# Moving the two rotary steps and the first head pair's scores ahead of the output projection

**Profiler page.** The page is one execution under the profiler, slowest core; times in us unless marked ns, Lnnn a source line. Parts: engine busy times, 40 slices in busy tenths (PEclk is TensorE's granted clock), DMA queues, the critical chain, the costliest instruction groups (busy, mean ns, idle before and its releaser), DMA issues.

```text
span 2097.3 us, 29342 instructions
## 1 busy us (share of the span) xinstructions
PE 2083.6 (99%) x11460; PEld 1792.0 (85%) x11460; DVE 1508.3 (72%) x1998; ACT 1058.3 (50%) x1529; POOL 21.8 (1%) x41
## 2 busy tenths in 40 slices
PE   9999999999999999999999999999999999999998
PEld 8888888888888888888888887888888888888887
DVE  6869676889889888898766766587555565556555
ACT  6655555554444334444456666565433444344443
POOL 0000000000000000000000000000000000000000
PEclk9999999999999999999999999999999999999999
DMA  8787334889889999889765525465555555555543
GB/s 335 276 311 274 109 131 171 302 310 337 324 314 337 370 370 359 328 337 337 297 255 188 197 77 201 171 231 184 198 192 190 193 188 197 187 197 182 200 183 120
DMA packets 74968, 506.40 MB, mean 241 GB/s; under 512 B 8730, under 2 KB 9226, under 8 KB 16976
## 3 DMA queue, kind: packets, MB, share of 16 engines
q1 hardware_dynamic: 70992, 488.67, 63.4%
q0 software_dynamic: 3120, 15.07, 2.0%
q10 hardware_dynamic: 720, 0.79, 0.1%
HBM read 501.79 MB, written 2.18 MB: 240 GB/s over the span
## 4 chain that ended last, share of the span: by engine, by line
PE 95%; DVE 2%; ACT 1%; issue 0%; DMA 0%; SPq 0%; DVEq 0%; ACTq 0%
PE region L1181 40%; PE region L1115 30%; PE region L1119 16%; PE region L1170 2%; PE bank L1278 1%; PE region L1171 1%; PE bank L1227 1%; PE bank L1237 1%; PE bank L1154 1%; DVE m_WLO L1948 1%; PE bank L1291 1%; ACT m_WHI L1561 1%; ACT m_SP L1641 0%; PE bank L1206 0%; DMA m_RAW<-in_nsa_w_in 0%
## 5 line engine op out<-in xcount | busy, mean ns | idle before, releaser
L1948 DVE TENSOR_TENSOR m_WLO<-m_RAW,m_WHI 128x1024 fp32r<-128x1024 f32 (+3 forms) x729 | 867.0, 1204 | 448.5 <-ACT m_WHI L1561 415.2
L1561 ACT ACTIVATE m_WHI<-m_RAW 128x1024 fp32r<-128x1024 f32 (+3 forms) x729 | 751.4, 1042 | 660.2 <-PE region L1181 305.2
L1181 PE MATMUL region<-m_WHI,m_HL 128*128 128x512 f32 x1152 | 359.9, 394 | 0.2 <-issue 0.2
L1115 PE MATMUL region<-m_HL,m_WHI 128*128 128x512 f32 x1472 | 357.4, 393 | 0.0
L1115 PE MATMUL region<-m_H,m_WHI 128*128 128x512 f32 x1376 | 328.7, 391 | 0.0
L1115 PEld LDWEIGHTS region<-m_HL,m_WHI 128*128 128x128 f32 x1472 | 269.5, 188 | 52.0 <-issue 0.3
L1115 PEld LDWEIGHTS region<-m_H,m_WHI 128*128 128x128 f32 x1376 | 252.9, 188 | 48.8
L1181 PEld LDWEIGHTS region<-m_WHI,m_HL 128*128 128x128 f32 x1152 | 212.9, 188 | 43.9 <-issue 1.3
L1984 DVE CUSTOM_DVE_ANT_0 m_RAW<-m_RAW,m_CROW,m_consts 128x2048 f32<-128x2048 f32 x96 | 225.1, 2345 | 0.0
L1181 PE MATMUL region<-m_WLO,m_HL 128*128 128x512 f32 x576 | 224.6, 390 | 0.0
L1181 PE MATMUL region<-m_WHI,m_HIDL 128*128 128x512 f32 (+1 forms) x512 | 198.3, 387 | 0.0
(11 more groups left out here) (338 smaller groups left out, 1734.2 us busy)
## 6 DMA issues: line engine op xcount, KB each, us to landing
m_RAW<-in_w_ff SPq DMA_DIRECT2D x124, 1024.0 KB, 4.8
m_RAW<-in_w_mod SPq DMA_DIRECT2D x96, 1024.0 KB, 6.6
m_RAW<-in_ffn_w_in SPq DMA_DIRECT2D x88, 1024.0 KB, 6.5
m_RAW<-in_ffn_w_out SPq DMA_DIRECT2D x44, 1024.0 KB, 6.9
m_RAW<-in_nsa_w_in SPq DMA_DIRECT2D x36, 1024.0 KB, 5.6
m_RAW<-in_nsa_w_out SPq DMA_DIRECT2D x16, 1024.0 KB, 5.0
m_RAW<-in_w_out SPq DMA_DIRECT2D x16, 1024.0 KB, 5.0
m_RAW<-in_w_first SPq DMA_DIRECT2D x8, 1024.0 KB, 6.5
```

Of the source, the lines that this page charges most:

```text
L1115: mm = e.matmul(region[s["reg"]][:, b, :], hi[:, i, c:c + 128], both[:, k + a + i, :, :].rearrange("p a s -> p (a s)"), start=k + a + i == ...
L1181: mm = e.matmul(o, lhs, rhs, start=start and i == 0, stop=fin and i == 2, skip_group_check=True)
L1561: e.activation(WHI[u % 4][:, 0:(z - a) * ncol], raw[:, a * ncol:z * ncol], ACT.Copy).then_inc(a_hi, 1)
L1948: e.tensor_tensor(WLO[u % 4][:, 0:m], raw[:, a * ncol:z * ncol], WHI[u % 4][:, 0:m].bitcast(F32), ALU.subtract).then_inc(v_lo, 1)
```

**Old kernel.**

| what | value |
|---|---|
| time, median of 3 | 2098.69 us |
| profiled execution, own time | 2099.12 us |
| profiled execution, span | 2097.3 us |
| granted TensorE clock, mean | 0.999 |
| TensorE (PE) busy | 2083.6 us, 99% |
| VectorE (DVE) busy | 1508.3 us, 72% |
| ScalarE (ACT) busy | 1058.3 us, 50% |
| GpSimd (POOL) busy | 21.8 us, 1% |
| chain that ended last, share on PE | 95% |

**Task.**

```python
q_b = jnp.einsum('bsr,rf->bsf', c_q, w_uq[l]).reshape(B, S, MLA_HEADS, MLA_QK_DIM)
q_nope = q_b[..., :MLA_NOPE_DIM]
q_rope = rope(q_b[..., MLA_NOPE_DIM:], positions)
kv_b = jnp.einsum('bsr,rf->bsf', c_kv, w_ukv[l]).reshape(B, S, MLA_HEADS, MLA_NOPE_DIM + MLA_V_DIM)
k_nope = kv_b[..., :MLA_NOPE_DIM]
v_b = kv_b[..., MLA_NOPE_DIM:]
...
s = (jnp.einsum('bqhd,bkhd->bhqk', qn_i, k_nope)
     + jnp.einsum('bqhd,bkd->bhqk', qr_i, k_rope)).astype(jnp.float32) * scale
s = jnp.where(causal[None, None], s, -jnp.inf)
p = jax.nn.softmax(s, axis=-1)
return jnp.einsum('bhqk,bkhd->bqhd', p.astype(v.dtype), v)
...
x = x + g1 * jnp.einsum('bsm,md->bsd', mix, w_out[l])
```

**Modification.** In the plan alone. Before, the two `rope` steps and the first `scores` were steps of the deque, taken up among the first weight tiles of `out2`. Now `rope` 0 stands directly behind the first slab of `ukv`; the deque is filled ahead of the fourth slab, at whose tick its first step (`scores` and `soft1` of unit 24) is taken; and `rope` 1 stands directly behind that.

```diff
@@ attention(), the scores step @@
-            if at + i == 24 and i < n:
-                side.extend([lambda: put("rope", 0), None, None, s1])
-            elif at + i == 25 and i < n:
-                side.extend([s1, lambda: put("rope", 1)])
-            else:
-                side.append(s1)
+            side.append(s1)
@@ make_plan(), the end @@
     run(*uq)
     drain()
-    run(*ukv)
+    run(ukv[0])
+    put("rope", 0)
+    run(*ukv[1:3])
+    attention(16, 8, 12, True, "h5", 8)
+    st["rate"] = 1
+    run(ukv[3])
+    put("rope", 1)
     st["rate"] = 1.5
-    attention(16, 8, 12, True, "h5", 8)
     run(out2[0], out2[1])
     run(out2[2], out2[3])
```

**Forecast.** The prediction took TensorE, busy for 99% of the span, to bound this stretch. Its terms summed as 2098.7 - 0.8 + 2.0 + 0.4 = 2100.3 us, with a range of 2097.4 to 2102.6 us.

**Outcome.** New time over old: 1.0012, so close to no change.

| | before | changed |
|---|---|---|
| time, median of 22 runs each | 2098.67 us | 2101.09 us |
| lowest to highest | 2098.05 to 2102.74 us | 2099.69 to 2104.75 us |
| profiled execution, own time | 2099.12 us | 2101.11 us |
| profiled execution, span | 2097.3 us | 2099.3 us |
| granted TensorE clock, mean | 0.999 | 0.998 |

The ratio is 1.0012, with a 95% interval from 1.0006 to 1.0017: 2.4 us slower, clear of the noise and inside the 0.2% that the prediction called no change.

The account below looks back on a forecast made before the run.

Parts of the forecast that it names:

- the 0.2% that the prediction called no change: Whole kernel: a time within 0.2% of 2098.7 us counts as the same, chance 0.88; faster 0.05, slower 0.07.
- +2.0 us for this step: First rotation ahead of the second key eviction on VectorE: eviction and fourth slab come about 2.0 us later on TensorE.
- 0.8 us from the third pair's scores: Third head pair's rotary scores on TensorE: their wait for the second rotation goes, -0.8 us.
- VectorE's wait for the exponentials: Softmax on VectorE: the moved second rotation should fall into this wait; no time set down for it.
- the +0.4 us for the second pair's maxima: Third pair's scores: no slack behind these maxima, with first maxima queued behind a key eviction and a split; estimated +0.4 us.
- That the change could gain little: Whole kernel: all TensorE waits here together are 1.8 us, so a gain over 0.2% has nothing to come from.

**Why the prediction was right, and where it was not.**

The main cause of the 2.4 us is the place of the first rotation. Its three VectorE operations stand ahead of the second key eviction, the fourth slab of the key and value expansion shares a PSUM region with the slab of that eviction, and TensorE waited 2.3 us for it instead of 0.4. With the rotation cut to 8 of 256 tokens in the same place, the kernel was 0.3 us slower than before and not 2.4; with three such operations put there in the kernel before and nothing else changed, it was 2.7 us slower. The prediction counted +2.0 us for this step by the rotation's length; the trace has +1.92.

The gain was sized about right. The prediction took 0.8 us from the third pair's scores, which had waited for the second rotation. That wait is gone, and with the second rotation alone moved and all steps kept at their distances the kernel took 2097.71 us, 0.9 us less than before; the interval of that ratio just includes no change. The second rotation did fall into VectorE's wait for the exponentials, as predicted.

The step that failed is the +0.4 us for the second pair's maxima, which were to hold up the third pair's scores. It took the end of VectorE's negation of the maxima, 1288.02 us in the kernel before, for what releases those scores; but they had started at 1287.96 already. What they wait for is that the second pair's scores have been copied out of the two PSUM banks, and that ended at 1287.80. In the changed kernel this copy ended at 1284.80 + 0.35 = 1285.15 us and the scores started at 1286.07, with 0.9 us to spare: nothing was added here, and the 0.2 us that they had waited before went too. Two other costs stood in its place:

- Transposes that wait for ScalarE's copies, 0.7 us by the changed kernel's waits. The old rotation steps had been spacers in the deque; without them two transposes that share a PSUM bank came to stand with no weight tile between them. This is larger than it looks: with the second rotation moved out of the deque and nothing else changed the kernel was 1.9 us slower, and an empty step in its place made it 0.9 us faster than before. In the changed kernel with the short first rotation, two empty steps behind the second pair's scores made it 1.3 us faster, and the transposes no longer waited.
- TensorE's clock behind the pause. The first pair's eight score products took 2.76 us against 1.47 for the second pair's, at a granted clock of 0.50. With the pause filled by 16 products the mean clock was 0.999 in all 11 executions, against nine of 22 without them, so it is the pause that brings the lower clock. What that costs is settled only within bounds. The profiled rows give about 1.5 us; the 13 executions of the changed kernel with a mean clock of 0.998 have a median of 2101.6 us and the nine with 0.999 one of 2100.2 us. The kernel with the filled pause was just 0.25 us faster in the median than all 22 together, and its transposes waited 0.5 us longer.

Counted by runs against their own kernel before: -1.0 us with the rotation short and the steps spaced, +1.3 us for the closer steps, +2.15 us for the rotation's full length, +2.4 us in all. The total came out 0.8 us above the forecast of 2100.3, because the clock and the spacing together cost more than the 0.4 us set down for later waits. That the executions at full clock, with 2100.2 us, meet the forecast to 0.1 us is in part luck: the transposes' wait, which it did not name, took the place of the one that it did. That the change could gain little was right too: the best kernel that leaves nothing out is 0.9 us below the kernel before.

**What to carry to other kernels.**

When TensorE is nearly always busy, look for the one wait that a piece of work ends, and also for the eviction that the same in-order engine has to make next: work moved ahead of an eviction that frees a PSUM region and that TensorE already waits for is paid nearly in full (here 1.9 of 2.0 us). A step that is taken out of a woven schedule is also a spacer; keep its slot empty, so that the move is tested without a shift of all steps behind it. Take what releases a wait from the program and not from the nearest row in time. A pause on TensorE can cost more than its length, because the products behind it may run at half the clock, as they did here.

**What the runs showed of the hardware that was not expected.**

TensorE's granted clock fell to 0.50, the lower of its two levels (1.2 of 2.4 GHz), after one pause of 2.3 us in a kernel that otherwise keeps it at 99% busy. It fell with a delay: the first nine products behind the pause, from 1272.39 to 1273.5 us, still ran at 1.00. The Trainium skill, "TensorE: Matmul & The Clock Gate", lists these two levels in the table of states of Part 1 on the clock gate; this case agrees, with stretches at 1.00 and at 0.50 and values between only where a stretch holds the change from one to the other. In the changed kernel 13 of 22 executions show the lower mean clock, and with the added VectorE work in the kernel before nine of 11, while the profiled one there kept a clock of 1.00 behind a pause of 2.6 us. Whether the clock falls thus differs between executions of one kernel; what decides it stays open.
